# Retention stage of a decoder step: decode states handled inside their own head, read by column tiles, with the norm's squares added on VectorE

**Profile.** How to read it: one execution, slowest core, us unless ns; L and a number is a source line. 1 busy time by engine, 2 the same in 40 slices (tenths; PEclk the granted TensorE clock), 3 DMA queues, 4 the chain that set the end, 5 groups by cost and what they waited for, 6 DMA issues and landing times.

```text
span 2604.5 us, 45497 instructions
## 1 busy us (share of the span) xinstructions
PE 2458.3 (94%) x19455; PEld 2280.5 (88%) x19455; DVE 1024.1 (39%) x1233; ACT 823.6 (32%) x1031; POOL 74.7 (3%) x151
## 2 busy tenths in 40 slices
PE   8999999999999699999999999999998878999995
PEld 8999998787877398999998999998786468999995
DVE  4233335243343545333335333344125766333243
ACT  4232123344444414222124222223113443322222
POOL 1000000010100100000000000000000000000000
PEclk9999999999999899999999999999999889999998
DMA  5522222263544321222222222222797822222221
GB/s 168 129 86 91 90 90 101 75 214 105 198 141 145 138 98 66 97 89 88 89 90 82 85 92 97 89 90 81 289 344 286 286 102 73 86 91 97 77 90 45
DMA packets 62150, 317.02 MB, mean 122 GB/s; under 512 B 7674, under 2 KB 7722, under 8 KB 40530
## 3 DMA queue, kind: packets, MB, share of 16 engines
q1 hardware_dynamic: 45506, 258.00, 28.4%
q0 software_dynamic: 16528, 57.35, 7.0%
HBM read 287.37 MB, written 27.95 MB: 121 GB/s over the span
## 4 chain that ended last, share of the span: by engine, by line
PE 56%; DVE 5%; ACT 1%; issue 1%; DMA 1%; SPq 1%; POOL 0%; DVEq 0%; ACTq 0%; POOLq 0%
PE PS L617 46%; PE PS L602 5%; PE PS L909 1%; DMA KPG<-cache_kt 1%; PE PS L665 1%; DVE SS L1639 1%; DVE X L1304 1%; DVE ST L1642 1%; PE PS L814 1%; SPq L412 0%; DVE X L1290 0%; DVE XL L1310 0%; PE PS L872 0%; PE PS L900 0%; SPq L414 0%
## 5 line engine op out<-in xcount | busy, mean ns | idle before, releaser
L1234 DVE TENSOR_TENSOR WL<-WR,WH 128x2048 fp32r<-128x2048 f32 x184 | 421.6, 2292 | 928.1 <-ACT WH L943 925.2
L617 PE MATMUL PS<-XH,WH 128*128 128x260 f32 x3776 | 763.1, 283 | 4.5 <-DVE WL L1234 2.4
L617 PE MATMUL PS<-XH,WL 128*128 128x260 f32 x3776 | 760.9, 283 | 0.0
L617 PE MATMUL PS<-XL,WH 128*128 128x260 f32 x3776 | 759.5, 283 | 0.0
L617 PEld LDWEIGHTS PS<-XH,WH 128*128 128x128 f32 x3776 | 581.9, 188 | 13.7 <-issue 8.5
L617 PEld LDWEIGHTS PS<-XH,WL 128*128 128x128 f32 x3776 | 582.1, 188 | 0.0
L617 PEld LDWEIGHTS PS<-XL,WH 128*128 128x128 f32 x3776 | 580.6, 188 | 0.0
L943 ACT ACTIVATE WH<-WR 128x2048 fp32r<-128x2048 f32 x184 | 351.2, 1909 | 454.9 <-PE PS L617 315.6
L617 PE MATMUL PS<-HH,WH 128*128 128x260 f32 x1344 | 272.5, 284 | 4.5 <-DVE X L1243 4.5
L617 PE MATMUL PS<-HH,WL 128*128 128x260 f32 x1344 | 270.2, 282 | 0.0
L617 PE MATMUL PS<-HL,WH 128*128 128x260 f32 x1344 | 269.8, 282 | 0.0
(11 more groups left out here) (227 smaller groups left out, 1925.6 us busy)
## 6 DMA issues: line engine op xcount, KB each, us to landing
WR<-w_in SPq DMA_DIRECT2D x88, 1024.0 KB, 4.9
WR<-w_out SPq DMA_DIRECT2D x32, 1024.0 KB, 4.9
WR<-w_ret_in SPq DMA_DIRECT2D x24, 1024.0 KB, 5.1
SB<-state POOLq DMA_DIRECT2D x32, 512.0 KB, 5.3
state_s<-SB POOLq DMA_DIRECT2D x32, 512.0 KB, 6.0
PG<-cache_kt SPq DMA_DIRECT2D x32, 512.0 KB, 4.8
KPG<-cache_kt SPq DMA_DIRECT2D x32, 512.0 KB, 7.6
PG<-cache_v SPq DMA_DIRECT2D x32, 512.0 KB, 5.2
```

Of the source, the lines that this page charges most:

```text
L617: mm = pe.matmul(PS[:, base + 2 * c + h, 0:HALF], w[:, r, k, c * P:c * P + P], a[:, k0 + k, h * HALF:(h + 1) * HALF], start=(first and k = ...
L1234: dve.tensor_tensor(WL[:, r, :, :], WR[:, r, :, :], WH[:, r, :, :].bitcast(F32), ALU.subtract).then_inc(lo_ready, 1)
```

**Starting point.**

| | before |
|---|---|
| median of three runs | 2606.36 us |
| profiled execution | 2606.32 us, span 2604.5 us |
| TensorE busy | 2458.3 us (94%) |
| VectorE busy | 1024.1 us (39%) |
| ScalarE busy | 823.6 us (32%) |
| GpSimd busy | 74.7 us (3%) |
| mean granted TensorE clock | 0.976 |

**Task.**

```python
q, k = rope(q), rope(k) * DK ** -0.5
# prompt: o = (q k^T * decay) v ; state at the end = sum of decayed k^T v
# decode, each of the 8 sequences has its own state, loaded from and stored to memory:
S_new[b] = gamma * S[b] + outer(k[b], v[b])
o[b] = q[b] @ S_new[b]
# both:
o = (o - mean(o)) * rsqrt(mean((o - mean(o)) ** 2) + eps)     # over DV
out = (silu(g) * o) @ w_out
```

**Change tried.**

- The decode of a head now starts in the same head: four sequences (k by v, new state, read) around the head's value products, the other four behind its norm sums, and their read behind the first unit of the next head. Four places for states in place of seven.
- Four states are read together. The products go to PS rows 32g to 32g+8, with g from 0 to 3, so to four column groups of the array. The decode outputs stand in a bank of 128 rows and are turned by full 128x128 transposes.
- ScalarE writes the four squares of a head's norm to four places, VectorE adds them (three additions), and one matmul against ONES sums over partitions in place of four.
- Scores, transposes and units are put in another order, with the scores and transposes among other banks. The copies KD and GD are gone.
- The casts of OG for the output projection start during the last head. The last head's second read stands inside the first unit of the projection and the turning of its decode output inside the second. The tiles that need a place still in use are cast to HX and copied later (OGH_KEPT). The rebuilding of X is split.
- The loop over heads 1 to 3 on TensorE, ScalarE and VectorE is written out.

```diff
-            def states_by_q(h, last, seqs):
-                for b in seqs:
-                    place, _ = s0_slot(None if last else 0, b)
-                    if b == 0:
-                        pe.wait_ge(spr_ready, h * 2 + 2)
-                        pe.wait_ge(dec_ready, h * 4 + 4)
-                    pe.wait_ge(sn_ready, h * 16 + (2 * b + 2))
-                    for t in range(2):
-                        mm = pe.matmul(PS[0:DEC, 6, :], QD[:, t, b * DEC:(b + 1) * DEC], SB[place][:, t, :],
-                                       start=(b == 0 and t == 0), stop=(b == DEC - 1 and t == 1))
-                    mm.then_inc(snq_done, 1)
+            def states_by_q(h, batch):
+                if batch == 0:
+                    pe.wait_ge(dec_ready, h + 1)
+                    pe.wait_ge(pt_ready, 4 * h + 3)
+                pe.wait_ge(sn_ready, 16 * h + 8 * batch + 8)
+                for t in range(2):
+                    for g in range(4):
+                        b = 4 * batch + g
+                        mm = pe.matmul(PS[32 * g:32 * g + DEC, 5, :], QD[:, t, b * DEC:(b + 1) * DEC], SB[g][:, t, :],
+                                       start=(batch == 0 and t == 0), stop=True, skip_group_check=True)
+                mm.then_inc(snq_done, 1)

             def new_turned(h):
                 pe.wait_ge(dn_ready, h + 1)
+                pe.wait_ge(rn_cent, 4 * h + 4)
                 for e in range(4):
-                    mm = pe.matmul(PS[:, 4, e * DEC:(e + 1) * DEC], ODEC[:, e * P:(e + 1) * P], IDN[0:DEC, 0:DEC],
-                                   start=True, stop=True)
+                    mm = pe.transpose(PS[:, 6, e * P:(e + 1) * P], ODEC[:, e * P:(e + 1) * P], IDN[:, :])
                 mm.then_inc(dt_done, 1)

# TensorE, order within a head, new
+                head_unit(0)
+                if h:
+                    states_by_q(h - 1, 1)
+                head_unit(1)
+                head_unit(2)
+                if h:
+                    new_turned(h - 1)
...
+                score(0, 7)
+                head_unit(3)
...
+                head_unit(4)
+                pe.wait_ge(vtk_ready, 4 * h + 4)
+                pe.wait_ge(pt_ready, 4 * h + 4)
                 for e in range(4):
+                    if e == 3:
+                        pe.wait_ge(ro_ready, 4 * h + 1)
                     for jb in range(TB):
-                        mm = pe.matmul(PS[:, (6, 7, 4, 5)[e], jb * P:SEQ], VTK[:, jb, e * P:(e + 1) * P],
+                        mm = pe.matmul(PS[:, (6, 7, 4, 6)[e], jb * P:SEQ], VTK[:, jb, e * P:(e + 1) * P],
                                        PT[:, strip_at(jb):strip_at(jb + 1)], start=(jb == 0), stop=(jb == TB - 1))
                     mm.then_inc(ro_done, 1)
+                states_by_q(h, 0)
...
-                for e in range(4):
-                    pe.wait_ge(rn_sq, h * 4 + e + 1)
-                    pe.matmul(PS[:, 5, :], ONES[:, :], RX[:, e % 2, 0:SEQ], start=(e == 0), stop=(e == 3)
-                              ).then_inc(rn_sqm, 1)
-                if not first:
-                    new_turned(h - 1)
+                head_unit(5)
+                pe.wait_ge(spr_ready, 2 * h + 2)
+                pe.wait_ge(rn_sqa, 3 * h + 3)
+                pe.matmul(PS[:, 4, :], ONES[:, :], SQS[0], start=True, stop=True).then_inc(rn_sqm, 1)

-            states_by_q(RH - 1, True, range(DEC))
-            new_turned(RH - 1)
             for i in range(4):
+                if i == 1:
+                    pe.wait_ge(og_kept, 4)
                 for r in range(2):
-                    unit(i * 2 + (UB["ret_out"] + r), r, UK, UK * r, HH, HL, r == 0, r == 1,
+                    unit(i * 2 + (UB["ret_out"] + r), r, UK, UK * r, OGH_KEPT if i else OGH, HL, r == 0, r == 1,
                          (res_done, i + 4) if i else (g_ready, 2 * RH),
-                         (og_hi, og_lo, UK * r) if i == 0 else None, mid=1 if i == 1 and r == 0 else None)
+                         (og_hi, og_lo, UK * r) if i == 0 else None, mid=1 if i == 1 and r == 0 else None,
+                         between=(None if i else (4, lambda: states_by_q(RH - 1, 1)) if r == 0 else
+                                  (2, lambda: new_turned(RH - 1))))

# ScalarE, within a head, new
+                k_by_v(h, (0, 1))
+                if h:
+                    act.wait_ge(dp_ready, 2 * h)
+                g_tile(4, 0)
+                k_by_v(h, (2, 3))
                 for e in range(4):
                     act.wait_ge(ro_done, h * 4 + e + 1)
...
+                    act.activation(SQS[e], RO[:, e, 0:SEQ], ACT.Square).then_inc(rn_sq, 1)
+                if last:
+                    og_cast(range(4, 10))
+                k_by_v(h, (4, 5, 6, 7))
+                for c in range(2):
+                    g_tile(5, c)
+                turn(5)

# VectorE, within a head, new
+                for e in range(1, 4):
+                    dve.wait_ge(rn_sq, 4 * h + e + 1)
+                    if e > 1:
+                        dve.wait_ge(rn_sqa, 3 * h + e - 1)
+                    dve.tensor_tensor(SQS[0], SQS[0], SQS[e], ALU.add).then_inc(rn_sqa, 1)
+                if last:
+                    og_low(range(4))
+                new_states(h, (4, 5, 6, 7))
```

More of the change, by code:

```diff
@@ L168, in trunk_kernel @@
         RA = at("RA", [P, 2, T], F32, off_ft + 4160)
+        SQS = [RX[:, 0, 0:SEQ], RX[:, 1, 0:SEQ], RA[:, 1, 0:SEQ], RA[:, 0, 0:SEQ]]
+        HX = at("HX", [P, KT, T], F32R, off_x)
+        OGH = ([HH[:, 4 * RH + d, :] for d in range(6)] + [HX[:, d, :] for d in (0, 1, 5, 6)]
+               + [HH[:, d, :] for d in range(10, 4 * RH)])
+        OGH_KEPT = [HH[:, 4 * RH + d if d < 6 else d, :] for d in range(4 * RH)]
         QT = at("QT", [P, NH, T], F32, off_hh)
@@ L262, in trunk_kernel @@
         spr_out = sem("spr_out")
-        s0_loaded = [sem(f"s0_loaded{i}") for i in range(7)]
+        s0_loaded = [sem(f"s0_loaded{i}") for i in range(4)]
         kv_ready = sem("kv_ready")
@@ L266, in trunk_kernel @@
         snq_done = sem("snq_done")
-        s_out = [sem(f"s_out{i}") for i in range(7)]
+        s_out = [sem(f"s_out{i}") for i in range(4)]
         qd_zero = sem("qd_zero")
@@ L459, in strip @@
                         .rearrange("a (p c) -> (a p) c", p=P)[:, 0:SEQ])
[L462 removed]
             def load_state(h, b):
[L465 to L472, removed]
+                n = nth_use(h, b)
+                if n > 1:
+                    pool.wait_ge(s_out[b % 4], 16 * (n - 1))
+                    pool.wait_ge(snq_done, n - 1)
+                pool.dma_start(SB[b % 4][:, :, :], state[b, h]).then_inc(s0_loaded[b % 4], 16)
             def store_state(h, b):
[L475 removed]
                 pool.wait_ge(sn_ready, h * 16 + 2 * b + 2)
[L477 removed]
+                pool.dma_start(state_s[b, h], SB[b % 4][:, :, :]).then_inc(s_out[b % 4], 16)
             def load_v(h, p):
@@ L495, in _ @@
                     pool.wait_ge(half_done, 2 * UB["ret_in"])
[L496 to L504, removed]
+                for b in range(4):
+                    load_state(h, b)
                 pool.wait_ge(v8_ready, h + 1)
+                if h:
+                    for p in range(2):
+                        pool.wait_ge(vbc_loaded[p], 32 * h)
                 pool.dma_start(v_rows, V8[:, :]).then_inc(v8_out, 16)
@@ L509, in _ @@
                 load_v(h, 1)
+                for p in range(2):
+                    load_v(h, p + 2)
+                    store_state(h, 2 * p)
+                    store_state(h, 2 * p + 1)
+                for b in range(4, DEC):
+                    load_state(h, b)
                 pool.wait_ge(spr_ready, h * 2 + 2)
                 pool.dma_start(state_p[h], SPR[:, :, :]).then_inc(spr_out, 16)
[L513 to L524, removed]
+                for b in range(4, DEC):
+                    store_state(h, b)
             pool.wait_ge(half_done, 2 * UB["q"])
@@ L574, in _ @@
                 pool.wait_ge(strip_loaded[r], 16 * (NH // 2))
-            for place in used:
-                pool.wait_ge(s_out[place], 16 * used[place][1])
+            for place in range(4):
+                pool.wait_ge(s_out[place], 16 * 2 * RH)
             pool.wait_ge(spr_out, 16 * RH)
@@ L585, in _, with unit, tile @@
         def _(pe):
-            def unit(u, r, nk, k0, xh, xl, first, last, free, fresh=None, mid=None, base=0):
+            def unit(u, r, nk, k0, xh, xl, first, last, free, fresh=None, mid=None, base=0, between=None):
+                def tile(a, k, h):
+                    a = a[k] if isinstance(a, list) else a[:, k, :]
+                    return a[:, h * HALF:(h + 1) * HALF]
                 pe.wait_ge(lo_ready, u + 2)
@@ L596, in unit @@
                     for k in range(nk):
+                        if between and k == between[0]:
+                            between[1]()
                         for part, pairs in enumerate((((WH, xh), (WL, xh)), ((WH, xl),))):
@@ L713, in head_unit, with score @@
```

(208 more changed lines are left out.)

222 lines of the change are left out of this document (62 added, 160 removed).

**Forecast.** The prediction took TensorE, busy through nearly all of retention, to bound the kernel where the change acts. Its terms summed as -40 - 10 + 3 - 20 - 3 + 10 = -60 us, so 2546 us, range 2530 to 2566.

**Effect.** Change in run time: -3.3%.

The kernel after the change takes 2519.89 us (median of four runs, 2517.60 to 2520.47) against 2606.59 us before (now also the median of four runs): 86.7 us less, a ratio of 0.9665 with a 95% interval of 0.9653 to 0.9678. The forecast was 2546 us with a range of 2530 to 2566, so the direction was right and the gain was larger than the range allowed.

A forecast was written before the change was run, and what follows sets the result against it.

The forecast's parts named there:

- State reads: 40 us forecast: 128 reads of 512 columns on TensorE's path: four groups of 32 rows take them from some 56 to 16 us.
- The squares: 10 us of work forecast: Sums of squares on TensorE's own path: of 32 instructions 24 go, another 10 us less.
- The turning of the decode outputs: 3 us more forecast: TensorE's turning of the decode outputs becomes wider and adds about 3 us.
- The lower clock: 3 us forecast: Clock of 0.86 between 860 and 920 us should fall less there, worth 3 us.
- Waits: 20 us gone and 10 us new forecast: TensorE's idle time: 20 us of waits expected to go, against 10 us given to new waits over four heads.
- The waits that went: Waits for new states (13.2 us), last decode norm (6.1) and squares (6.0): 20 us of them expected to go.
- The new waits: 10 us over four heads, for a head's first four states and for g's last tiles on ScalarE behind four more sequences.
- The chain that I feared: A head's first four states must pass from V8 through memory, ScalarE and VectorE during unit 4 and the value products.
- a way to a slower kernel: Each head waits about 20 us, twice, on v rows, k by v and new states: about 2640 us; slower, chance 0.03.

**Why the forecast had the direction right and the gain too small.**

The kernel took 2519.89 us in place of 2606.59 us, 86.7 us less, where I had forecast 60 us less (2546 us, range 2530 to 2566).

**The main cause.** Between the start of retention and the first mean of the output projection the kernel became 85.7 us shorter. 60.5 us of this are work of TensorE, and 44.6 of these are the narrow state reads. The other 25.2 us are idle time of TensorE, 19.7 of them in the tail between the last head and the output projection.

- *The reads.* Four state reads with 8 output rows each now run side by side in four column groups: 16 instructions of 512 columns take 1.90 us in place of 7.03 us. With all reads put back into one group, and nothing else changed, the kernel took 2560.72 us, 40.8 us more.
- *The tail.* The last head's decode (its new states, their read, the turning of its output) and the casts for the output projection no longer stand alone behind that head's norm. The stretch between the last head and the projection fell from 45.3 to 3.2 us, and its idle time from 21.9 to 2.2 us. With all of that head's decode and the casts put behind its norm again the kernel took 2556.20 us, 36.3 us more. That is more than the old tail's waits can have cost. The kernel with this put back waits 37.2 us there, in part because it has four places for states where the old one had seven: VectorE stood idle for 10.1 us until a state was loaded.
- *The squares* come third. Three quarters of their matmuls gave way to additions on VectorE: with four matmuls per head put back the kernel took 2526.45 us, 6.6 us more.

Term by term:

- *State reads: 40 us forecast.* Right. Putting them back costs 40.8 us. Their busy time fell by 44.6 us (59.8 to 15.2), some 2 us of which were the lower clock. The rate was taken from another part of the same kernel that wrote to four groups of 32 rows, 0.25 ns a column; the reads after the change run at 1.90 us for 8,192 columns, 0.23 ns a column. The Trainium skill, page "TensorE: Matmul & The Clock Gate", Part 3 (Packing small matmuls), says that small matmuls whose outputs start at different 32-row strips of PSUM run concurrently in separate column tiles, with a measured speedup of 2.38 for three tiles. The trace agrees that they run side by side, with 7.03 / 1.90 = 3.7 for four.
- *The squares: 10 us of work forecast.* Right as work: 32 instructions in 15.6 us became 8 in 4.1 us. Their wait of 6.0 us went too, since the sum now stands behind a unit of 12 us.
- *The turning of the decode outputs: 3 us more forecast.* The sign was wrong. The old form was 16 matmuls of 8 columns (32 instructions), which took 5.0 us, four of them 1.05 us and the last four, at the lower clock, 1.87 us. The new form is 16 full transposes in 2.4 us, four of them in 0.60 us. The forecast priced the new ones and left out what the old ones cost.
- *The lower clock: 3 us forecast.* About right. Before, sixteen reads behind the 9.80 us wait took 9.40 us, while eight at the full 2.4 GHz took 3.60 us, so some 2 us were lost there (9.40 less 2 x 3.60). The turning behind the 6.10 us wait took 1.87 us in place of 1.05 us, at a granted clock of 0.50, which is 1.2 GHz. The first 3 to 4 us of the output projection ran at the lower clock before and after the change alike (granted 0.51 before, 0.55 after, with pairs of matmuls of 0.64 us in place of 0.40 us), so nothing was won there.
- *Waits: 20 us gone and 10 us new forecast, 10 us net.* This is the step that failed. TensorE's idle time from the start of retention to the projection's first mean fell from 30.6 to 5.4 us, 25.2 us net. That is 15 us of the 27 us that were missing. The waits that went were 28.4 us, and the new ones were 3.2 us.

The new waits were an allowance and not a sum. The chain that I feared is real: the new states of a head's first four sequences go from the v rows through memory, ScalarE and VectorE. But it ends before its read, by 6.9 us in the third head (674.9 us, read at 681.8 us) and by 6.7 to 7.1 us in the others. Each link's duration stood in the timeline of the kernel before, and could have been summed against the unit of 12 us and the 8.8 us of value products that stand over the chain. The run with that read put ahead of the value products, 8.8 us earlier, shows that the slack is this and no more. TensorE then waits 1.8 to 1.9 us in each head, 7.3 us in all, and the kernel took 2530.93 us, 11.0 us more.

The waits that went were also undercounted. Those for new states (13.2 us), for the decode norm (6.1 us) and for the squares (6.0 us) all went, and so did 2.0 of the 3.0 us for the turned v and the 1.1 us for the projection's first cast. What is new is 2.2 us at the start of the output projection, where ScalarE is late with the last gate tile behind four sequences of the decode, and 1.0 us more for X inside the projection (1.7 us in place of 0.7).

The other 12 us or so that were missing are mostly work. TensorE's busy time fell by 60.5 us where 50 were forecast (40 + 10 + 3 for the clock, less 3 for the turning). Nearly 5 of these 10.5 us are the turning, some 2 the reads, 1.5 the squares, and some 2 us belong to no group that I can name.

The forecast also named a way to a slower kernel: each head would wait about 20 us, twice, on this chain, because loads and stores share four places. No head waited on it. Its price did not add up either: 100 us above 2546 us are 2646 us and not 2640, and 20 us twice in four heads are 160 us.

How the tail was emptied is shown by two partial undoings. With the read, the turning and the casts back behind the last norm, but the decode's making left early, the kernel took 2527.51 us (7.6 us more, with a wait of 9.1 us for the decode norm). With the casts early, but half of the last head's sequences late, it took 2528.08 us (8.2 us more, with a wait of 10.7 us for the new states). Both parts are needed, and without either the kernel loses about 8 us. Without both, and with the other half of the sequences late as well, it loses 36 us, more than twice their sum. The links then stand one behind the other, and the wait for a load is among them; I did not take the two apart.

What stays open: in the heads the reads (29.9 us), the squares (8.6 us), the turning (0.3 us) and the idle time (6.5 us) come to 45.3 of the 47.3 us gained there, and I can't place the other 2 us. The new order of scores, transposes and units, the copies that are gone and the loop written out were not put back one by one; beyond their part in the idle time, these 2 us are all that the trace leaves for them. The late tail was tried with four places for states only, not with the seven of before.

**What to carry to other kernels.**

Matmuls with at most 32 output rows that stand on TensorE's path should be written to separate 32-row strips and issued side by side; look for a place in the same kernel that already does it, and take the price from there. When work is moved to run behind TensorE's own work, sum its chain from the trace and compare it with the time of the units above it, in place of setting aside a round number for new waits. A pipeline that carries work into the next iteration leaves it bare after the last one: count that tail in full, with its waits, its reduced clock and whatever the next stage could have started meanwhile.

**What the runs showed of the hardware.**

- Four column groups gave 3.7 times the rate for fp32 matmuls with 8 output rows (1.90 us against 7.03 us for 16 instructions of 512 columns), although each matmul still takes 592 ns from its start to its end. A mean duration per instruction says nothing of such a gain; the busy sum of the group does.
- Very small fp32 matmuls were dearer than full transposes: 4 matmuls of 8 rows by 8 columns (8 instructions) took 1.05 us, and 4 transposes of 128x128 (4 instructions) took 0.60 us.
- Idle time lowered the clock in some places and not in others. The read behind a 10.74 us wait took 3.29 us in place of 1.90 us, and the window with TensorE busy 7.38 of 38.5 us had a granted clock of 0.60. The same wait of 2.2 us at the projection's start was followed by a granted clock of 0.55 over 3.8 us in the kernel after (pairs of matmuls took 0.64 us in place of 0.40 us), and by 1.00 over 3.7 us in the kernel with the reads in one group. TensorE had done the same unit and the same sum of squares before it in both, and I can't say what made the difference.
